# A hybrid encoder layer on eight cores: the walk between the z product and the merge as a written table, and an earlier bias load

**Profiler page.** The page is one execution under the profiler, slowest core; times in us unless marked ns, Lnnn a source line. Parts: engine busy times, 40 slices in busy tenths (PEclk is TensorE's granted clock), DMA queues, the critical chain, the costliest instruction groups (busy, mean ns, idle before and its releaser), DMA issues.

```text
span 421.9 us, 13580 instructions; the slowest of 8 cores (410.3 to 421.9 us)
## 1 busy us (share of the span) xinstructions
PE 382.2 (91%) x5912; PEld 233.8 (55%) x5912; DVE 204.6 (48%) x488; ACT 156.7 (37%) x344; POOL 70.9 (17%) x76
## 2 busy tenths in 40 slices
PE   0999999996998999978899998988897999999995
PEld 0568785594556776744467565555555534444520
DVE  1939978475157867513652744366032103333410
ACT  3725644677454353341252142110131215333500
POOL 1501000334305005409401620000000000000000
PEclk9999999999898999998999999999999899999999
DMA  7986225551472313493141337877889889999994
GB/s 212 320 279 193 97 77 172 196 162 51 150 214 90 103 55 100 171 209 138 53 152 53 103 103 272 265 245 225 286 277 299 256 263 301 322 337 336 337 315 171
DMA packets 23413, 83.96 MB, mean 199 GB/s; under 512 B 2595, under 2 KB 3387, under 8 KB 23227
## 3 DMA queue, kind: packets, MB, share of 16 engines
q1 hardware_dynamic: 23355, 83.10, 61.5%
HBM read 82.82 MB, written 0.27 MB: 197 GB/s over the span
## 4 chain that ended last, share of the span: by engine, by line
PE 70%; DMA 10%; DVE 7%; issue 5%; ACT 5%; POOL 2%; SPq 0%; DVEq 0%; POOLq 0%; ACTq 0%
PE g_bank L982 17%; PE g_bank L1070 10%; PE g_bank L986 9%; DMA raw_hi<-in_stream 4%; PE g_bank L1074 4%; PE g_bank L972 4%; DMA bias<-bias_rows 3%; PE d_bank L1139 3%; PE d_bank L1158 3%; PE d_bank L1143 2%; DMA xt<-in_xs 2%; PE g_bank L974 2%; PE d_bank L944 1%; PE d_bank L1214 1%; PE d_bank L952 1%
## 5 line engine op out<-in xcount | busy, mean ns | idle before, releaser
L1070 PE MATMUL g_bank<-hT_hi,w_hi 128*128 128x512 f32 x64 | 26.9, 421 | 10.8 <-ACT hT_hi L1654 10.2
L1838 DVE TENSOR_TENSOR w_lo<-raw,w_hi 128x1024 fp32r<-128x1024 f32 x18 | 24.3, 1358 | 19.0 <-ACT w_hi L1533 18.9
L982 PE MATMUL g_bank<-raw,ho 128*32 128x512 f32 x224 | 30.1, 607 | 0.0
L2187 DVE TENSOR_TENSOR wx<-d_bank,cst 128x256 f32<-128x256 f32 x50 | 19.1, 419 | 22.3 <-PE d_bank L1143 21.0
L2199 DVE TENSOR_TENSOR yx<-yx,d_bank 128x256 f32<-128x256 f32 x48 | 18.1, 416 | 23.8 <-PE d_bank L1158 23.3
L2271 DVE SCALAR_TENSOR_TENSOR u_c<-d_bank,par,u_c 128x64 f32<-128x64 f32 x44 | 9.5, 277 | 40.0 <-ACT u_c L1810 40.0
L1775 ACT COPY yx<-d_bank 128x256 f32<-128x256 f32 x25 | 9.3, 371 | 52.2 <-PE d_bank L1143 52.1
L1070 PE MATMUL g_bank<-hT_lo,w_hi 128*128 128x512 f32 x64 | 26.2, 409 | 1.0 <-DVE hT_lo L1970 1.0
L1070 PE MATMUL g_bank<-hT_hi,w_lo 128*128 128x512 f32 x64 | 26.1, 408 | 0.0
L1919 DVE SCALAR_TENSOR_TENSOR dnc<-dnq,par,dnc 128x512 f32<-128x512 f32 x32 | 24.1, 752 | 3.4 <-ACT dnc L1587 2.6
L1533 ACT CAST w_hi<-raw 128x1024 fp32r<-128x1024 f32 x18 | 18.9, 1050 | 12.1 <-PE g_bank L1074 5.3
(11 more groups left out here) (448 smaller groups left out, 806.1 us busy)
## 6 DMA issues: line engine op xcount, KB each, us to landing
raw<-in_stream SPq DMA_DIRECT2D x69, 512.0 KB, 4.7
raw_more<-in_stream SPq DMA_DIRECT2D x28, 512.0 KB, 9.9
raw_late<-in_stream SPq DMA_DIRECT2D x21, 512.0 KB, 7.9
raw_hi<-in_stream SPq DMA_DIRECT2D x17, 512.0 KB, 5.3
raw_chain<-in_stream SPq DMA_DIRECT2D x9, 512.0 KB, 7.1
xt<-in_xs SPq DMA_DIRECT2D x3, 516.0 KB, 9.0
cst<-in_consts SPq DMA_DIRECT2D x1, 1519.5 KB, 18.3
mx<-in_mem SPq DMA_DIRECT2D x1, 1024.0 KB, 7.0
```

The costliest lines, as they stand in the source:

```text
L982: last = mm(bank[OWN * h + q:OWN * h + q + 32, :], own[:, q:q + 32], w[:, 512 * h:512 * h + 512], start=first, stop=final)
L1070: last = mm(banks[0][:, :], w[:, k, :], x_[:, kt, :], start=start, stop=stop)
L1838: v.tensor_tensor(lo_of(u), raw_of(u), hi_of(u).bitcast(F), ALU.subtract).then_inc(lo_made, 1)
L2187: ins = v.tensor_tensor(w, heads(filled(f + g)[:, 0:256]), pairs, ALU.mult)
```

**Timings so far.**

| what | before |
|---|---|
| median of 3 runs | 424.2 us |
| the profiled execution, its own time | 423.77 us |
| its span, slowest core (core 6) | 421.9 us |
| spans of the other cores | 410.3 to 421.3 us |
| TensorE matmul busy | 382.2 us (91%) |
| VectorE busy | 204.6 us (48%) |
| ScalarE busy | 156.7 us (37%) |
| GpSimd busy | 70.9 us (17%) |
| moved by DMA | 83.96 MB, mean 199 GB/s |

**Reference program.**

```python
def reference(x, mem, ...):                      # x (1,512,1024), mem (1,256,1024), float32
    h = rmsnorm(x, norm_mix_g[l])
    aq, ak, av, dq, dk, dv, dz, db, da, mq, gates = _split(h @ w_in[l], IN_SPLITS)
    y_attn = windowed_gqa(rmsnorm(aq), rmsnorm(ak), av, attn_sink[l], rel_bias_table)   # |i-j| <= 128, T5 bias
    y_dn = deltanet_branch(dq, dk, dv, dz, db, da, ...)                                 # gated delta rule, both ways, chunks of 64
    y_mem = memory_cross_attention(mq, rmsnorm(mem, mem_norm_g[l]), mem_w_kv[l], ...)
    g_attn, g_dn, g_mem = jnp.split(jax.nn.sigmoid(gates), 3, axis=-1)
    merged = g_attn*(y_attn @ w_br_attn[l]) + g_dn*(y_dn @ w_br_dn[l]) + g_mem*(y_mem @ w_br_mem[l])
    x = x + merged @ w_out[l]
    u = dwconv_centred(rmsnorm(x, norm_ffn_g[l]) @ ffn_w_up[l], ffn_conv_w[l]) + ffn_conv_b[l]
    u_gate, u_val = jnp.split(u, 2, axis=-1)
    x = x + (jax.nn.silu(u_gate) * u_val) @ ffn_w_down[l]
```

**Modification.** The dealing code (`slot_stages`, `lane_stages`, `merge_lane`, the weights) is gone. The order from `zq` to the second half of the merge's first product is a string, `WALK`, in which a number is that many product pieces and a word is a short step. The products come in the same order as before. Further: the read-back of `bias` is issued at `mxn 1`, early in the `dn` products, into another place in memory, and its four masking steps stand among the `zq` pieces; `edge_k` and `edge_n` come much later; the key scaling of attention is a step of its own (`anorm3`); GpSimd's wait ahead of its first `decs` is on the `akv` product and not on `kT`; the memory scores' maximum and its negation are done in two halves, and ScalarE waits for each; one tile of the delta keys' scaling (`POOL_SCALES` 3 to 2) goes from GpSimd to VectorE.

```diff
-POOL_SCALES = 3
+POOL_SCALES = 2
-def slot_stages(s): ...
-def lane_stages(slots, apart): ...
-def merge_lane(order, lane, fill): ...
+WALK = """
+1 baT 1 mxs.1 edge_a 4 mx.0 mx.1 bias_keys.0 bias_keys.1 2 nat.0.0 bias_keys.2 nat.0.1 2 bias_keys.3 nat.0.2 nat.0.3 5
+nat.0.4 gates_p 1 dnnorm.0 gates_s gates_a 2 kT dqT decs.1 gates_b 1 nat.1.0 1 dec.1 1 nat.1.1 1 nat.1.2 2 levw.1.0
+nat.1.3 nat.1.4 2 qsilu akvsq.0 levw.1.1 1 akvsq.1 akvsq.2 3 levy.1.1 2 levw.1.2 3 levy.1.2 3 anorm decs.2 1 levw.1.3
+dec.2 4 levy.1.3 root.a 2 anorm2 1 levw.2.0 levw.1.4 mqnorm 3 levw.2.1 levy.1.4 1 anorm3 root.mq 2 levy.2.1 levw.1.5 4
+levw.2.2 mqnorm2 levy.1.5 1 levy.2.2 3 uw.1 1 mknorm.0 1 mn.1 1 levw.2.3 1 mknorm.1 3 root.mk levy.2.3 3 decs.3 1
+levw.2.4 1 mknorm.2 1 dec.3 3 levy.2.4 qss 1 edge_k 2 levw.3.0 levw.2.5 qn levw.3.1 2 edge_n levy.2.5 2 mkT 1 uw.2
+levy.3.1 aT levw.3.2 1 mqT levy.3.2 1 mn.2 mscore decs.4 1 attn_s.0 levw.3.3 dec.4 1 attn_m.0 levy.3.3 2 attn_e.0
+mscale levw.4.0 2 levw.3.4 attn_d.0 mtrans levw.4.1 levy.3.4 2 levy.4.1 1 attn_p.0 levw.4.2 levw.3.5 1 mout levy.3.5
+levy.4.2 1 attn_o.0 levw.4.3 uw.3 attn_s.1 mn.3 levy.4.3 2 decs.0 1 attn_m.1 attn_e.1 levw.4.4 2 attn_d.1 2 dec.0
+levy.4.4 1 attn_p.1 levw.0.0 levw.4.5 1 levw.0.1 levy.4.5 1 attn_o.1 levy.0.1 2 uw.4 levw.0.2 4 mn.4 levy.0.2 state0 1
+zT edge_p 1 levw.0.3 chain.1 3 edge_q levy.0.3 chain.2 2 levw.0.4 1 edge_m chain.3 1 levy.0.4 1 chain.4 1 levw.0.5 2
+chain.5 levy.0.5 chain.6 1 uw.0 6 scanv 2 scans 2 edge_o 1 oT 2 oss 10
+"""
+def walked(text, products):
+    out = []
+    for word in text.split():
+        name, *numbers = word.split(".")
+        if name.isdigit():
+            out += products[:int(name)]
+            del products[:int(name)]
+        else:
+            out.append((name, *(int(n) if n.isdigit() else n for n in numbers)))
+    assert not products, products
+    return out
...
+    products = [("zq",), ("akv",), ("am",), ("mkv", 0), ("mkv", 1), ("gate", 0), ("gate", 1), ("by", 0), ("by", 1), ("gate", 2), ("bd", 0)]
+    order += walked(WALK, [piece for key in products for piece in pieces(*key)])
...
-        bias = place("bias", [T, AH, KEYS], bias0)
-        sc = after("sc", [T, 4, KEYS])
+        sc = place("sc", [T, 4, KEYS], bias0)
...
+        bias = after("bias", [T, AH, KEYS])
...
-                if st == pieces("mkv", 1)[-1]:
+                if st == ("mxn", 1):
                     sync.wait_ge(bias_out, 16)
-                    sync.wait_ge(g_full, G_FIRST[st[1]] + MT)
...
-                    act.wait_ge(mem_max, 1)
                     for j in range(2):
+                        act.wait_ge(mem_max, j + 1)
...
+                elif kind == "anorm3":
                     for kg in range(3):
...
-                        pool.wait_ge(g_full, G_FIRST[("akv",)] + 3)
+                        pool.wait_ge(m_scaled, MT)
...
-                        fk = D_FIRST[("kT",)] + 4
-                        pool.wait_ge(d_full, fk + 1)
+                        pool.wait_ge(g_full, G_FIRST[("akv",)] + G_FILLS["akv"])
```

More of the change, by code:

```diff
@@ L254, in pieces @@
     return [("piece", key, i, part) for i in range(max(1, len(product_units(key)))) for part in range(PARTS.get(key[0], 1))]
[L257 to L272, removed]
@@ L275, in lane_stages @@
[L275 to L283, removed]
@@ L286 @@
[L286 to L326, removed]
@@ L397, in walk_order @@
+    order += walked(WALK, [piece for key in products for piece in pieces(*key)])
     merge, first, second = pieces("bd", 1), pieces("wout", 0), pieces("wout", 1)
-    order += pieces("bd", 0) + merge[:3] + [("mgT", 0)] + merge[3:] + first[:3] + [("mgT", 1)] + first[3:] + second[:3] + [("h2T", 0)] + second[3:]
+    order += merge[:3] + [("mgT", 0)] + merge[3:] + first[:3] + [("mgT", 1)] + first[3:] + second[:3] + [("h2T", 0)] + second[3:]
     for b in range(WIDE_UP):
@@ L618, in encoder_layer @@
         assert early_end <= bias0
-        g_mem = after("g_mem", [P, D])
+        memt_end = at_end[0]
         x_sq = place("x_sq", [P, KT, XW], bias0)
-        bias = place("bias", [T, AH, KEYS], bias0)
-        sc = after("sc", [T, 4, KEYS])
+        sc = place("sc", [T, 4, KEYS], bias0)
         pT = after("pT", [P, 3, 4, T])
         mkT = after("mkT", [P, MH, N_MEM])
-        mqT = after("mqT", [P, MH, T])
         msc = after("msc", [T, MH, N_MEM])
+        assert at_end[0] >= memt_end
+        bias = after("bias", [T, AH, KEYS])
+        bias_end = at_end[0]
+        g_mem = after("g_mem", [P, D])
+        mqT = place("mqT", [P, MH, T], bias_end)
         mpT = after("mpT", [P, MT, MH, T])
@@ L2125, in _ @@
                         h2 = slice(2 * j, 2 * j + 2)
-                        ins = v.tensor_reduce(st_s[0:T, 0, h2], filled(f + j)[0:T, :].rearrange("p (h m) -> p h m", h=2), X, ALU.max)
-                    link(ins)
-                    v.tensor_scalar(st_s[0:T, 6, :], st_s[0:T, 0, :], -1.0, None, ALU.mult).then_inc(mem_max, 1)
+                        link(v.tensor_reduce(st_s[0:T, 0, h2], filled(f + j)[0:T, :].rearrange("p (h m) -> p h m", h=2), X, ALU.max))
+                        v.tensor_scalar(st_s[0:T, 6, h2], st_s[0:T, 0, h2], -1.0, None, ALU.mult).then_inc(mem_max, 1)
                 elif kind == "mscale":
```

**After the run.** Run time went down by 3.5%.

The kernel after the change takes 409.25 us (median of 4 runs, 408.87 to 410.68), the kernel before 424.24 us in the same comparison (4 runs, 423.9 to 425.89). The ratio is 0.9652, with a 95% interval of 0.9609 to 0.9695: 15.0 us, 3.5%, faster.

The account below looks back on a forecast made before the run. TensorE was taken to bound the kernel where the change acts, with 15.8 us idle between 100 and 290 us; 4 us from the bias hole plus 1.5 us from other waits made 5.5 us, so 418.7 us, range 411.5 to 424.5.

Parts of the forecast that it names:

- The gain outside the bias hole: Other waits, spread over the rest of 15.8 us TensorE idle between 100 and 290 us: 1.5 us from larger producer-reader distances.
- bias hole: 180 to 210 us, TensorE waiting behind the late bias read-back and masks: 4 of 7.5 us won by issuing it early.
- stops in issue: Between 180 and 210 us, transfers busy 0.96: another cause of idle time, so only 4 of 7.5 us counted as won.
- one dip: Middle stretch of 180 to 210 us, granted clock 0.83: if half clock for 3.4 us, it costs another 1.7 us.
- the gain mostly carries through the tail: Tail, transfers only 0.81 busy between 330 and 350 us: TensorE frees buffers earlier, so the 5.5 us should mostly reach the end.
- The way to the slower side: Stream holds the tail, bias read-back holds up the stream during dn, table makes new waits: 427 us; slower chance 0.13.

**Why the prediction was wrong.**

The main cause of the 15 us: TensorE stood still less, 7.5 us a core instead of 18.4 in the walk from the z product to wout, and ran at half clock 3.4 us instead of 14.1. Those two are 10.9 + 5.4 = 16.3 us, all of what the walk lost, and 2.5 us of them came back in the tail. By what ended them, TensorE's stops over the walk fell, in us a core, from 8.1 to 2.4 where the profile shows no releaser (most of this just behind the arrival of an instruction block), from 4.75 to 1.85 for VectorE and from 3.7 to 0.8 for ScalarE; for GpSimd they rose from 1.2 to 1.95. What did it: with the bias read-back and its masks early but the old dealt order the kernel was 5 to 6 us faster than before (ratio 0.9878, and 0.9857 with the other small edits), and with the table's order up to piece 85 of the walk (near 180 us) besides, the ratio was 0.9675, against 0.9652 for the whole change.

- *The direction was right*: faster was forecast, at 418.7 us, and 409.25 us was measured, below the low end of 411.5.
- *The gain outside the bias hole, taken as 1.5 us, was the step that failed.* Of the 15.8 us that TensorE was idle between 100 and 290 us, 10.0 lay outside the stretch of 180 to 210 us where the bias was; after the change 2.5 us are left there (slowest core of each execution), 7.5 less. Changing nothing but the positions up to piece 85 brought about 8 us: from ratio 0.9857 with all steps dealt to 0.9675 with the table there. I had the right view (15.8 us idle on the profiled core), and wrote off most of it without asking what each wait was. Two of them were TensorE waiting for VectorE's `yx`, an operand of its next small matmuls: 1.5 us behind the three operations of a norm (the same in the kernel before), and 1.1 us behind the key scaling (0.7 us a core before). Each was an order of steps on another engine, and the table changes that order: up to the end of mkv, the memory product, the waits for VectorE fell from 3.9 to 1.3 us a core between the two orders. A stop of 1.45 us at a `dec` step that the table places one piece later went as well; in the kernel before it was only 0.4 us, the other small edits had made it longer.
- *The bias hole was sized about right, and only half explained.* I gave it 4 us, and moving the bias alone measured 5. I put it on GpSimd's late masks, and set aside a part for stops in issue. TensorE's waits for GpSimd are only 0.6 us a core there; 3.54 us of the profiled core's hole were a stop that ended just behind an instruction block, while the bias transfer, 528 packets of 1.3 KB, and the weights kept the transfers 0.96 busy. But the mask that TensorE took at 195.71 us was ready only 0.14 us before, and did not depend on that stop, so without the stop TensorE would have waited for the mask instead (an estimate from the eight traces: 3.5 of 3.7 us a core). The two causes lay side by side, and moving the read-back took both away. The stops behind instruction blocks fell from 7.5 to 4.05 us a core with the bias early and nothing else changed (5.04 with the other small edits as well). Some of it was paid back: the early masks delay GpSimd's scaling of the keys, and waits for GpSimd rose from 0.64 to 2.8 us earlier in the walk.
- *The clock was mis-sized.* I counted one dip, 1.7 us, in one window of one core. Over the walk a core had 14.1 us at half clock before (7.05 us lost) and 3.4 after (1.7 lost): 5.4 us won. The granted clocks of all runs bear this out: over the whole program a core was at half clock for 17.5 us before, in the mean of 14 runs, and for 5.4 us after, in the mean of 4, so 6 us of loss went.
- *That the gain mostly carries through the tail was right.* The stretch after the walk went from 103.8 to 106.3 us, so 2.5 of 16.3 us came back. The two largest waits in the tail of the slowest core after (line waited for, releaser, us in total, times, longest; `xn` is the norm ahead of the MLP, `in_stream` the weights):

```profile
PE d_bank L840 <- DVE xn L1843: 4.0, 1, 4.0
PE g_bank L853 <- DMA raw_more<-in_stream: 1.3, 2, 0.7
```

Over all cores, waits for transfers in the tail rose from 1.6 to 3.0 us. With the dealt order and only two weight units on the way instead of three the tail starved outright (437.11 against 419.92 us), so little slack is left in the stream.
- *The way to the slower side did not happen*: neither the bias read-back at 49.0 us nor its wait held up the stream, as TensorE reached the z product at 65.8 us before and 65.6 after, in the mean.

Open stays which of the positions up to piece 85 carries how much, since only the half as a whole was run; how the 5 us of the bias divide between late masks and late instructions; and why the clock dips follow some groups of stops and not others, for which no run was made. That they became rarer together with the idle time is measured; that the idle time causes them was not isolated.

**What to carry to other kernels.**

Where TensorE bounds a kernel and is 91% busy, list every wait of its idle time on all cores before sizing a reordering: a short step on another engine that stands in front of the one TensorE needs can cost most of its duration (three VectorE operations, 2.1 us together, cost a wait of 1.5 us), and the clock time won beside the idle time came to half as much again here. Order by the other engines' queues, too, and not only by the distance between producer and reader. Where two stops follow each other, look at what was ready when: the later one can hide behind the earlier, and removing either alone wins little. A large transfer of small packets in a busy stretch went together with late instruction blocks here; issue it early, and look at what its consumer then stands in front of.

**What the runs showed of the hardware.**

- TensorE stops just behind its instruction blocks. In the kernel before, stops over 0.8 us marked "issue" took 8.2 us a core, and all 38 ended 1.1 to 1.7 us after a 16 KB block of the instruction queue had landed (7% of the time lies there); in the kernel after there are 9 such stops, 1.7 us a core. They lie where small matmuls are dense and the transfers busy: in the 5 us ahead of them TensorE did 25 matmuls a us and the transfers were busy 0.91 of the time, against 17 and 0.50 over the walk. Between mkv and wout, with the order of work fixed, they fell from 5.04 to 2.33 us when two instead of three weight units were on the way.
- The same 5912 matmuls and weight loads leave 223.2 us of walk before and after, once idle time and half of the half-clock time are taken off; the kernels in between lie within 0.7 us of it (242.3 - 15.6 - 3.2 = 223.5 with the dealt order). With the bias late in the table, 2.7 us of the half-clock time fell into the stop itself, where it costs nothing; counted only where TensorE worked, it leaves 239.8 - 13.5 - 3.7 = 222.6.
- Cores that run the same program differ: in one execution of the kernel before by 11.6 us in span, 14.4 to 21.3 us in idle time of the walk and 10.2 to 20.5 us in time at half clock. Over the other recorded runs of it the spans differed by 6.0 to 15.3 us, and in the four of the kernel after by 5.3 to 7.4 us.
